# Normed rows of the conformer convolution kept in one place per chunk, and a new order of reads at the end of the prologue

**Profile.** How to read it: one execution, slowest core, us unless ns; L and a number is a source line. 1 busy time by engine, 2 the same in 40 slices (tenths; PEclk the granted TensorE clock), 3 DMA queues, 4 the chain that set the end, 5 groups by cost and what they waited for, 6 DMA issues and landing times.

```text
span 5170.8 us, 86202 instructions; the slowest of 8 cores (5152.4 to 5170.8 us)
## 1 busy us (share of the span) xinstructions
PE 4709.7 (91%) x31988; PEld 3060.7 (59%) x31988; DVE 2221.7 (43%) x3789; ACT 938.4 (18%) x1850; POOL 574.6 (11%) x750
## 2 busy tenths in 40 slices
PE   0499999998989999999999999998994699999998
PEld 0266666654556666666666666665673466666665
DVE  7335455553454354555534554544334311221245
ACT  1310100015305001000231000003334430000002
POOL 0100000013003000000130000004432120000000
PEclk9999999999999999999999999999997799999999
DMA  9576676656474766766567667643656344444342
GB/s 287 132 179 163 174 173 173 167 142 124 90 182 88 171 172 173 175 172 167 143 121 175 174 171 173 170 87 85 127 107 145 86 82 74 74 74 74 68 77 87
DMA packets 317945, 708.36 MB, mean 137 GB/s; under 512 B 86752, under 2 KB 128224, under 8 KB 279904
## 3 DMA queue, kind: packets, MB, share of 16 engines
q0 software_dynamic: 51232, 335.66, 36.3%
q1 hardware_dynamic: 266304, 367.18, 22.5%
HBM read 1006.66 MB, written 31.72 MB: 201 GB/s over the span
## 4 chain that ended last, share of the span: by engine, by line
PE 79%; DMA 11%; DVE 4%; issue 2%; ACT 2%; SPq 2%; POOL 1%; DVEq 0%; ACTq 0%; POOLq 0%
PE bank L1149 50%; PE bank L1163 22%; DMA SB<-adaw 7%; PE bank L1201 2%; DMA hphase<-SB 2%; DVE SB L1415 2%; PE bank L1259 2%; PE bank L1233 1%; PE bank L1173 1%; POOL SB L1625 1%; ACT SB L1289 1%; DMA SB<-wstream 1%; SPq L1739 1%; DMA yphase<-SB 1%; DVE SB L1480 0%
## 5 line engine op out<-in xcount | busy, mean ns | idle before, releaser
L1149 PE MATMUL bank<-SB 128*128 128x352 bf16 x19200 | 2904.3, 314 | 74.2 <-ACT SB L1289 45.1
L1149 PEld LDWEIGHTS bank<-SB 128*128 128x128 bf16 x19200 | 1880.2, 98 | 1065.9 <-issue 76.9
L1163 PE MATMUL bank<-SB 128*128 128x352 bf16 x9216 | 1435.9, 315 | 67.9 <-DVE SB L1480 32.9
L1163 PEld LDWEIGHTS bank<-SB 128*128 128x128 bf16 x9216 | 902.8, 98 | 560.0 <-issue 82.5
L1415 DVE SCALAR_TENSOR_TENSOR SB<-SB 128x512 f32<-128x512 f32 x1080 | 814.1, 754 | 427.4 <-DMA SB<-adaw 394.4
L1480 DVE SCALAR_TENSOR_TENSOR SB<-bank,SB 128x352 f32<-128x352 f32 x1248 | 720.3, 582 | 428.6 <-PE bank L1163 419.9
L1464 DVE TENSOR_TENSOR SB<-SB,bank 128x352 bf16<-128x352 f32 x528 | 274.2, 519 | 1325.3 <-PE bank L1149 1290.2
L1303 ACT ACTIVATE SB<-bank 128x352 f32<-128x352 f32 x528 | 244.2, 463 | 2437.6 <-PE bank L1149 2433.0
L1617 POOL DMA_DIRECT2D SB<-wstream x324 | 174.7, 540 | 3680.1 <-PE bank L1149 2396.2
L1625 POOL TENSOR_TENSOR SB<-SB 128x352 f32<-128x352 f32 x264 | 251.4, 967 | 603.6 <-DVE SB L1444 455.7
L1289 ACT ACTIVATE SB<-SB 128x352 bf16<-128x352 f32 x288 | 190.1, 673 | 126.0 <-POOL SB L1625 73.6
(11 more groups left out here) (80 smaller groups left out, 1075.2 us busy)
## 6 DMA issues: line engine op xcount, KB each, us to landing
SB<-wstream POOLq DMA_DIRECT2D x295, 1024.0 KB, 8.8
SB<-adaw SPq DMA_DIRECT2D x1152, 256.0 KB, 4.5
SB<-wstream POOLq DMA_DIRECT2D x32, 768.0 KB, 7.4
xspill<-SB SPq DMA_DIRECT2D x20, 704.0 KB, 5.0
SB<-xspill SPq DMA_DIRECT2D x20, 704.0 KB, 9.1
SB<-xT SPq DMA_DIRECT2D x3, 2816.0 KB, 15.2
outT<-SB SPq DMA_DIRECT2D x12, 704.0 KB, 3.3
SB<-hphase SPq DMA_DIRECT2D x48, 88.0 KB, 2.9
```

The costliest lines, as they stand in the source:

```text
L1149: ins = e.matmul(bank[z[0]][:, 0:TN], lhsT=pc[:, kc * 256 + half * 128:kc * 256 + half * 128 + 128], rhs=hb[:, kc, ts_[ti]], start=(kc == ...
L1163: ins = e.matmul(bank[y[0]][:, 0:TN], lhsT=pc[:, j * 512 + dcl * 128:j * 512 + dcl * 128 + 128], rhs=AB[:, chunks[j], ts_[ti]], start=(j = ...
```

**Starting point.**

| what | value |
|---|---|
| times of three runs | 5180.41, 5667.83, 5828.46 us |
| profiled execution | 5172.32 us |
| its span, slowest core | 5170.8 us |
| granted clock, median of each die | 0.976 and 0.975 |
| PE busy over the span | 4709.7 us (91%) |
| first 130 us | PE busy 8.18 us, DVE 93.26 us, DMA share 0.96 |
| 130 to 200 us | PE busy 9.94 us, DVE 18.21 us, DMA share 0.86 |
| 200 to 260 us | PE busy 46.14 us, DMA share 0.19 |
| 3900 to 4000 us, five stretches of 20 | PE busy 18.20, 10.57, 2.02, 7.99, 2.80 us; clock 0.83, 0.74, 0.62, 0.67, 0.50 |
| 4000 to 4100 us | PE busy 47.99 us, clock 0.70 |
| 4100 to 4500 us, each 100 | PE busy 100.00 us |

**Reference program.**

```python
cond = jax.nn.silu(c)
for i in range(2):
    mod = (cond @ ada_w[i] + ada_b[i]).reshape(bsz, 3, 3, 2048)
    shift, scale, gate = mod[:, :, 0], mod[:, :, 1], mod[:, :, 2]
    h = modulate(rms_norm(x, norm_g[i, 0]), shift[:, 0], scale[:, 0])
    x = x + 0.5 * gate[:, 0, None, :] * swiglu_ffn(h, ffn_w_in[i, 0], ffn_w_out[i, 0])
    h = modulate(rms_norm(x, norm_g[i, 1]), shift[:, 1], scale[:, 1])
    y = gmlp_mixer(...) if i == 0 else conv_mixer(...)
    x = x + gate[:, 1, None, :] * y
    ...                                  # a second feed-forward half-step
return rms_norm(x, final_g)

def conv_mixer(h, w_in, b_in, dw_w, dw_b, ln_g, ln_b, w_out, b_out):
    a, g = jnp.split(h @ w_in + b_in, 2, axis=-1)
    y = a * jax.nn.sigmoid(g)
    y = causal_depthwise_conv(y, dw_w, taps=31) + dw_b
    y = jax.nn.silu(layer_norm(y, ln_g, ln_b))
    return y @ w_out + b_out
```

**Modification.** It has two parts. In the convolution, chunks 0 and 1 of each pass keep the two `hq` buffers, and each later chunk's normed rows are written over the columns that chunk `cc - 2` had in `xs`, which silu has already read. The reads back (`h_back`) and the reloads of x are queued in five groups per pass instead of chunk by chunk, each group behind one wait for its writes.

In the prologue, the low part of the eighth block is made right after its high part; before, the step stood behind the first load of the ninth block in VectorE's program. x of tiles 1 and 2 is read at loads 109 and 128 instead of 92 and 109; weight pieces 1 to 3 are let go at load 112 instead of 126, the rest at 128. Modulation steps between matrix products begin 16 us (of the planner's clock) later.

```diff
+ADA_START = 16.0
+PRO_PIECES = {104: 1, 112: 4, N_PRO: 10 ** 9}
+H_GROUPS = [range(0, 2), range(2, 6), range(6, 10), range(10, 14), range(14, 16)]
...
                 self.emit("ada_hi", b, self.block_at.get(b - 1))
+                if i + 1 == N_PRO:
+                    self.emit("ada_lo", b)
+                    self.late.append([3, (b, l, s, cb)])
             yield
-        self.emit("ada_lo", b)
-        self.late.append([3, (b, l, s, cb)])
+        if i + 1 != N_PRO:
+            self.emit("ada_lo", b)
+            self.late.append([3, (b, l, s, cb)])
...
-            if self.ada_done(0, 0, 11) and (self.ada_hold or late):
+            if self.ada_done(0, 0, 11) and (self.ada_hold or late) or self.now < ADA_START:
                 break
...
+    def h_group(self, p, k, over):
+        for cc in H_GROUPS[k]:
+            self.emit("h_back", p, cc, k, over)
+        if k:
+            for ti in ((0, 1) if p == 0 else (2,)):
+                self.reload(ti, k - 1, ("ln_h", KC * p + 4 * k), ("h_out%d_%d" % (p, k), 16 * len(H_GROUPS[k])))
...
-            for cc in range(KC + 2):
-                if cc < KC:
-                    self.emit("ln_out", p, cc)
-                if cc > 1:
-                    self.emit("h_back", p, cc - 2, in_over[p])
-                if 1 <= cc <= KC:
-                    self.emit("h_out", KC * p + cc - 1)
-                    if cc % 4 == 0:
-                        for ti in ((0, 1) if p == 0 else (2,)):
-                            self.reload(ti, cc // 4 - 1, ("ln_h", KC * p + cc))
-                if cc < KC:
-                    yield
+            for cc in range(KC):
+                self.emit("ln_out", p, cc)
+                self.emit("h_out", p, cc)
+                if cc % 4 == 3:
+                    self.h_group(p, cc // 4, in_over[p])
+                yield
+            self.h_group(p, 4, in_over[p])
...
             if u == N_PRO:
-                self.ada_step()
                 self.flush_late(0)
...
-            if u == 92:
-                self.emit("x_load", 1, 0)
-            if u == 104:
-                self.gate = 104
-                self.piece_limit = 1
+            if u in PRO_PIECES:
+                self.gate = u
+                self.piece_limit = PRO_PIECES[u]
                 self.pump()
                 self.gate = None
             if u == 109:
+                self.emit("x_load", 1, 0)
+            if u == N_PRO:
                 self.emit("x_load", 2, 0)
-            if u == 126:
-                self.gate = 126
-                self.piece_limit = 10 ** 9
-                self.pump()
-                self.gate = None
...
+    def h_rows(p, cc):
+        c0 = 2 * pass_cols(p).start
+        at = hq[cc][:, 0:4 * UP[p]] if cc < 2 else xb[:, cc - 2, c0:c0 + 4 * UP[p]]
+        return at.rearrange("p (g u) -> p g u", g=4)
...
                     rows = xs[:, cc, pass_cols(p)].rearrange("p (g u) -> p g u", g=4)
-                    made = hq[m % 2][:, 0:4 * UP[p]].rearrange("p (g u) -> p g u", g=4)
+                    made = h_rows(p, cc)
                     e.wait_ge(S["ln_x"], m + 1)
-                    if m > 1:
-                        e.wait_ge(S["h_out%d" % (m % 2)], 16 * (m // 2))
+                    if p and cc == 0:
+                        e.wait_ge(S["h_out0_0"], 32)
+                    if cc > 1:
+                        e.wait_ge(S["ln_h"], m - 1)
...
-                    p, cc, over = a
-                    m = KC * p + cc
-                    e.wait_ge(*sem(over))
-                    e.wait_ge(S["h_out%d" % (m % 2)], 16 * (m // 2 + 1))
+                    p, cc, k, over = a
+                    if cc == H_GROUPS[k][0]:
+                        e.wait_ge(*sem(over))
+                        e.wait_ge(S["h_out%d_%d" % (p, k)], 16 * len(H_GROUPS[k]))
```

More of the change, by code:

```diff
@@ L1103, in build_program @@
               "ln_m", "ln_root", "ln_rstd", "ln_c", "ln_x", "ln_h", "final"]
+    names += ["h_out%d_%d" % (p, k) for p in range(2) for k in range(5)]
     names += ["cvec", "samec", "samep"]
-    names += ["y_out0", "y_out1", "y_out2", "yq0", "yq1", "yq2", "yq3", "yq4", "yq5", "yq6", "h_out0", "h_out1", "hb0", "hb1"]
+    names += ["y_out0", "y_out1", "y_out2", "yq0", "yq1", "yq2", "yq3", "yq4", "yq5", "yq6", "hb0", "hb1"]
     from contextlib import ExitStack
@@ L1706, in sync @@
                 elif kind == "h_out":
-                    m, = a
-                    p, cc = divmod(m, KC)
-                    e.wait_ge(S["ln_h"], m + 1)
+                    p, cc = a
+                    e.wait_ge(S["ln_h"], KC * p + cc + 1)
                     e.dma_start(out=hsc_d[p][cc].rearrange("g q u -> q g u"),
-                                in_=hq[m % 2][:, 0:4 * UP[p]].rearrange("p (g u) -> p g u", g=4)
-                                ).then_inc(S["h_out%d" % (m % 2)], 16)
+                                in_=h_rows(p, cc)).then_inc(S["h_out%d_%d" % (p, (cc + 2) // 4)], 16)
                 elif kind == "h_back":
-                    p, cc, over = a
-                    m = KC * p + cc
-                    e.wait_ge(*sem(over))
-                    e.wait_ge(S["h_out%d" % (m % 2)], 16 * (m // 2 + 1))
+                    p, cc, k, over = a
+                    if cc == H_GROUPS[k][0]:
+                        e.wait_ge(*sem(over))
+                        e.wait_ge(S["h_out%d_%d" % (p, k)], 16 * len(H_GROUPS[k]))
                     rows = hsc_d[p][cc].rearrange("g (c s) u -> (g c) s u", s=4)
```

**After the run.** Faster: a run takes 1.3% less time than it did.

The changed kernel takes 0.9868 of the time before (95% interval 0.9826 to 0.9911): 5109.16 us at its lowest against 5177.39, 68 us less.

A forecast was written before the change was run, and what follows sets the result against it. TensorE's idle time in the prologue and convolution's end was taken as the limit, with VectorE setting the convolution's pace afterwards. Gains of 27 + 65 = 92 us from about 5175 gave 5083 us, range 5045 to 5125.

The forecast's parts named there:

- Both mechanisms that it named: Prologue: VectorE's 36.09 us wait for the ninth block's first load goes; convolution's end: ScalarE's 55.8 us buffer waits go.
- both terms of its sum: 27 us gained in the prologue, after later x takes the rest of 36; 65 of 97.6 us in the convolution's end.
- The step that failed in the convolution: Convolution's end: 65 of 97.6 us of waits gained, the rest replaced by VectorE's work, setting the pace, and DRAM trips.
- The step that failed in the prologue: Prologue: x of tile 2 near 190 us, its product near 228, leaving about 27 of the 36 us.
- The direction and the two places: Kernel 1.8% faster, by acting where TensorE stands idle: in the prologue and in the convolution's end.
- nothing else moves: Whole kernel: the change acts in the prologue and the convolution's end, and nowhere else.
- The way to slower that was named: Grouped reads back and earlier weight pieces hold up the queue and last modulation loads more than waits gone: 5190 us.

**Why the gain was a quarter smaller than predicted.**

The forecast was 92 us less, 1.8%; the kernel takes 1.3% less, 68 us between the lowest times. Both mechanisms that it named are the ones that act, and both terms of its sum were too large. For the prologue it had 27 us: with the changed prologue alone on the old convolution the kernel took 5155.87 us against 5175.88, 20 us less, and the median span of cores 4 to 7 was 10 us less (5151.3 against 5161.5). For the end of the convolution it had 65 us, of which 46 came on every core.

**The main cause, in the convolution.** Before, ScalarE's silu (L1388) waited for one of two buffers to be written out, 69.8 us from 3900 to 4110 us, and the sigmoid of the next item (L1349) stood behind it in ScalarE's program. Timeline of ACT before, 3935 to 3972 us:

```profile
3954.32 1.81 ACT L1388 ACTIVATE SB<-SB 128x176 bf16<-128x176 f32 x4 [9.93 <-DMA hphase<-SB]
...
3957.44 0.56 ACT L1349 ACTIVATE SB<-bank,SB 128x352 f32<-128x352 f32 x1
```

VectorE needs the sigmoid (63.7 us of waits from 3900 to 4110 us), and its filter matrices, which stand behind that, are what TensorE waited for (82.7 us). In the changed kernel the silu waits for no write; TensorE's waits for filters fell to 25.2 us and for squares from 25.2 to 3.8, and the stretch from the statistics of pass 0's layer norm to the output's second tile fell from 205.1 to 159.2 us. That is 46 of the 66 us of this core (core 2, as in all rows here). The changed prologue with the old convolution had the full 205.6 us back, so the 46 us belong to the convolution's half of the change.

That half has two sides that were not tried apart: a place for each chunk, and the reads back in groups. Before, SyncE's queue had each chunk's read back behind the wait for its own write, and the next chunk's write behind that read, so that the writes went out one at a time. SyncE's waits for pass 0's writes, from the statistics to the last filter product, before (3912 to 4031 us) and after (3892 to 4005 us):

```profile
SPq L1717 <- DMA hphase<-SB: 45.4, 16, 9.7
```

```profile
SPq L1730 <- DMA hphase<-SB: 5.7, 2, 4.1
```

So the silu was held by the queue's order as well as by the number of buffers, and how much of the 46 us each of them carries stays open.

**The step that failed in the convolution** was what takes the place of the waits. The forecast counted 65 of 97.6 us of waits as gained and left the rest to VectorE's work, which was said to set the pace (two passes over each chunk and the filters), and to trips through DRAM; neither had a price, and the reloads of x were put at nothing. VectorE was soon done. Timeline of DVE after, 3930 to 4010 us (L1614 is the second pass, L1569 the filter matrices, L1246 TensorE's filter products):

```profile
3952.08 1.06 DVE L1614 TENSOR_TENSOR SB<-SB 128x704 f32<-128x704 f32 x1
...
3974.08 3.48 DVE L1569 TENSOR_TENSOR SB<-SB 128x1152 bf16<-128x1152 bf16 x4 [11.65 <-PE bank L1246]
```

Its last pass over pass 0 ends at 3953 us; from there it waits for TensorE, and TensorE for y, the gated rows on their way back from DRAM, 42.3 us in three pieces. The normed rows now leave and come back faster, the reloads of x follow them closely, and all of it falls together with the trips of y. Windows of the changed kernel (PE, PEld, DVE, ACT and POOL busy, granted clock, DMA share, GB/s):

```profile
3932.00:3952.00 20.00, 10.62 (x99) 8.00 (x96) 15.43 (x18) 16.21 (x41) 7.61 (x9) 0.67 0.93 202
3952.00:3972.00 20.00, 0.83 (x12) 0.86 (x13) 6.42 (x7) 6.22 (x16) 4.33 (x6) 0.50 0.91 196
```

With y put first in SyncE's queue the waits only changed places: the stretch took 156.8 us, and 165.0 with the last y first as well. With eight reloads of 704 KB moved out of it, it took 143.2 us, 16 less than changed. So some 16 of the 19 us that were missing go to reloads that the forecast did not price. That the stretch is then 62 us shorter than before, near the 65 of the forecast, is luck: the 65 was a count without a working, and for a kernel that keeps the reloads where they are. How much of the waits for y that are left is due to the small packets of the normed rows themselves was not tried.

**The step that failed in the prologue** was the price of the later reads. That the 36 us wait of VectorE, for the first load of the ninth block, would go was right: the first product came 28 us earlier. The forecast put tile 2's first product at 228 us by looking at x of tile 2 alone, and took the 27 us gained there as gained at the end. It came at 243.24. Three weight pieces let go at load 112 share the DMA engines with the last loads of modulation, so that the eighth block is split at 157.98 us instead of 148.06; and x of tile 1, now behind all those loads and beside the pieces, is there only at 178, with ScalarE waiting 15.07 us for it. Tile 1's first product comes at 211 us and tile 2's 32.5 us behind it, the same distance as before. With the pieces held to load 126, the split was at 148.37 and tile 2's product at 230.18; with the old places of x too, at 227.40, and the kernel took 5095.26 us in all. So removing the wait (together with the later background steps, which were not tried apart) is worth 30 us at tile 2's first product, about what the forecast counted, and the new order of reads took 16 of them, the pieces 13 and the places of x 3.

The Trainium skill ("DMA: Bandwidth & Descriptors", section "Issuing engines are not separate DMA queues") says that transfers started by different engines end up on the same 16 DMA engines and interleave there. This case agrees: with the pieces let go early on GpSimd's queue, VectorE waited 3.83 and 5.86 us for loads on SyncE's, and with the pieces held back these two waits were gone.

**What held.** The direction and the two places. That nothing else moves held only in part: from the output product of the convolution on, the changed kernel stays 65.9 to 65.7 us ahead until the end, but its lead grew from 14.1 us at the first product of tile 2 to 20.0 at the statistics of pass 0 on this core, and no run shows why. The way to slower that was named, the grouped reads back and the earlier weight pieces holding things up by more than the waits that go, exists for the pieces, with 13 us at tile 2's first product; for the order of the queue no run shows a loss, since putting y first gained 2.4 us at most, which is within the spread of the cores.

**What to carry to other kernels.**

When a wait for a buffer is taken off an engine, look at what that engine's speed lets loose on the DMA engines, and add up every transfer that then falls into the stretch: here eight reloads of 704 KB, which could come later without a loss behind the stretch, cost 16 us. Loads that the critical path is waiting for should have the DMA engines to themselves; prefetch on another queue took its share from them here, 13 us at tile 2's first product. And a step that only finishes a sum should not stand, in an in-order program, behind a load of the next sum: taking it out, with the later background steps, was worth 30 us at tile 2's first product.

**What the hardware showed beyond that.**

A DMA share near one says little on bytes. From 0 to 90 us the DMA engines of the changed kernel were busy at 0.97 and moved 294 GB/s with large loads; from 3932 to 3952 us they were busy at 0.93 and moved 202 GB/s. Between pass 0's and pass 1's statistics 30,912 of 36,296 packets are under 512 bytes:

```profile
DMA packets 36296, 17.82 MB, mean 158 GB/s; under 512 B 30912, under 2 KB 35648, under 8 KB 35648
```

The Trainium skill ("DMA: Bandwidth & Descriptors", section "Specifications") gives 512 bytes as the least transfer for the full rate; the two rates point the same way, though the stretch mixes sizes and no run here isolates them.

TensorE's idle stretches in the convolution's end cost more than their length. Timeline of PE after:

```profile
3898.36 1.60 PE L1246 MATMUL bank<-SB 128*128 128x88 bf16 x36
...
3914.17 2.80 PE L1246 MATMUL bank<-SB 128*128 128x88 bf16 x36 [9.44 <-DVE SB L1569]
```

From 3893 to 3900 us, with TensorE busy throughout, the granted clock was 1.00 (2.4 GHz) and 36 filter products took 1.60 us; behind the first wait, of 9.44 us, it was at 0.50 (1.2 GHz), and 36 of the same shape took 2.80 us.
